# The linear attention of the second mixer, run under the projections of its softmax attention

**Profiler page.** The page is one execution under the profiler, slowest core; times in us unless marked ns, Lnnn a source line. Parts: engine busy times, 40 slices in busy tenths (PEclk is TensorE's granted clock), DMA queues, the critical chain, the costliest instruction groups (busy, mean ns, idle before and its releaser), DMA issues.

```text
span 2757.8 us, 35963 instructions
## 1 busy us (share of the span) xinstructions
PE 2525.2 (92%) x15146; PEld 2189.3 (79%) x15146; DVE 1606.2 (58%) x2233; ACT 996.0 (36%) x1224; POOL 81.4 (3%) x116
## 2 busy tenths in 40 slices
PE   3998878998998999998998977999998988999997
PEld 3998647998997869988997746788887846788886
DVE  6886175876877175445552143547994044647995
ACT  2332143334332132223331131436772022436773
POOL 0000000000000004320000000000000000000000
PEclk9999979999998999999999967899999999899999
DMA  7885303774774420004553400647994420646991
GB/s 306 319 317 183 115 23 148 286 269 162 296 283 177 153 77 1 1 1 153 207 191 123 145 2 0 244 183 283 370 356 173 145 76 1 243 184 264 371 370 48
DMA packets 47248, 499.77 MB, mean 181 GB/s; under 512 B 4968, under 2 KB 9448, under 8 KB 9840
## 3 DMA queue, kind: packets, MB, share of 16 engines
q1 hardware_dynamic: 42480, 490.52, 47.0%
q10 hardware_dynamic: 4608, 6.96, 0.8%
HBM read 496.40 MB, written 1.06 MB: 180 GB/s over the span
## 4 chain that ended last, share of the span: by engine, by line
PE 85%; DVE 9%; ACT 2%; DMA 1%; issue 1%; POOL 1%; ACTq 0%; DVEq 0%; POOLq 0%
PE PS L502 26%; PE PS L1052 23%; PE PS L546 13%; PE PS L467 2%; PE PS L893 2%; PE PS L815 2%; PE PS L802 2%; PE PS L811 1%; PE PS L1149 1%; PE PS L485 1%; DMA xT<-x_in 1%; PE PS L634 1%; POOL work L2361 1%; PE PS L599 1%; PE PS L1103 1%
## 5 line engine op out<-in xcount | busy, mean ns | idle before, releaser
L502 PE MATMUL PS<-x_part_hi,w_up_hi 128*128 128x256 f32 x1408 | 407.0, 289 | 31.6 <-DVE x_part_lo L1678 22.6
L502 PE MATMUL PS<-x_part_lo,w_up_hi 128*128 128x256 f32 x1408 | 403.4, 287 | 0.0
L502 PE MATMUL PS<-x_part_hi,w_up_lo 128*128 128x256 f32 x1408 | 403.1, 286 | 0.0
L2166 DVE TENSOR_TENSOR ring_low<-ring,m_w_up 128x2048 fp32r<-128x2048 f32 x128 | 293.0, 2291 | 133.1 <-ACT m_w_up L1485 133.1
L1485 ACT ACTIVATE m_w_up<-ring 128x2048 fp32r<-128x2048 f32 x128 | 245.3, 1916 | 186.1 <-PE PS L1052 186.1
L502 PEld LDWEIGHTS PS<-x_part_hi,w_up_hi 128*128 128x128 f32 x1408 | 275.1, 195 | 34.1 <-issue 24.1
L502 PEld LDWEIGHTS PS<-x_part_lo,w_up_hi 128*128 128x128 f32 x1408 | 275.4, 196 | 0.0
L502 PEld LDWEIGHTS PS<-x_part_hi,w_up_lo 128*128 128x128 f32 x1408 | 275.2, 195 | 0.0
L1052 PE MATMUL PS<-m_w_up,xg_hi 128*128 128x512 f32 x640 | 254.2, 397 | 3.9 <-DVE work L2180 3.9
L1052 PE MATMUL PS<-ring_low,xg_hi 128*128 128x512 f32 x640 | 253.5, 396 | 0.0
L1052 PE MATMUL PS<-m_w_up,xg_lo 128*128 128x512 f32 x640 | 252.6, 395 | 0.0
(11 more groups left out here) (451 smaller groups left out, 4446.3 us busy)
## 6 DMA issues: line engine op xcount, KB each, us to landing
ring<-stream SPq DMA_DIRECT2D x133, 2048.0 KB, 7.8
ring<-stream SPq DMA_DIRECT2D x88, 1536.0 KB, 6.5
work<-stream SPq DMA_DIRECT2D x48, 1024.0 KB, 8.2
hT<-stream SPq DMA_DIRECT2D x16, 1024.0 KB, 7.9
ring<-stream SPq DMA_DIRECT2D x3, 1152.0 KB, 5.5
const<-const_tables ACTq DMA_DIRECT2D x1, 2400.5 KB, 18.7
work<-bias_scratch ACTq DMA_DIRECT2D x2, 1024.0 KB, 10.4
xT<-x_in ACTq DMA_DIRECT2D x1, 1024.0 KB, 25.6
```

The lines of the kernel that those rows point to most:

```text
L502: last = mm(out, w[a][:, lo:lo + P], x[b][:, at:at + T], start=start and i == 0, stop=stop and i == 2, skip_group_check=skip)
L2166: tt_(ring_low[n][:, part], ring[n][:, part], m_w_up[g % 3][:, :].bitcast(F32), ALU.subtract).then_inc(S("up_split"), 1)
```

**Timings so far.**

- time, median of three runs: 2767.78 us (2764.78 to 2769.05)
- the profiled execution: time, span: 2759.62 us, 2757.8 us
- TensorE busy: 2525.2 us (92%)
- VectorE busy: 1606.2 us (58%)
- ScalarE busy: 996.0 us (36%)
- the chain of waits that ends last, by engine: TensorE 85%, VectorE 9%, ScalarE 2%, DMA 1%, issue 1%, GpSimd 1%
- `ab`: from about 1480 us to 1720 us: 
- eight tiles summed by a matrix of ones (L467, 16 instructions): 3.6 us

**Reference program.**

```python
def mixer_ab(h, w_in, gate_b, conv, head_norm, w_out, rel_bias):   # in short
    aq, ak, av, bq, bk, bv, bo, gates = split(h @ w_in)
    # A: causal, dilated softmax attention, 8 heads of 64, bias by distance
    a = softmax(aq @ ak.T + bias[distance] + mask) @ av
    # B: linear attention with an input and a forget gate, 4 heads of 128
    q, k = silu(causal_conv(bq)), silu(causal_conv(bk))
    logf = log_sigmoid(gates.forget); b = cumsum(logf)   # per block of 128 tokens
    D = b[t] - b[s] + gates.input[s] ; m = max(D, carried + b)
    S = exp(D - m) * (q @ k.T) / sqrt(128)
    num = S @ bv + exp(carried + b - m) * (q @ state)
    y = head_norm(num / max(|den|, exp(-m))) * sigmoid(bo)
    return concat(a, y) @ w_out
```

**Change tried.**

- `ab` projects the inputs of the linear attention first (pieces 3, gates, 4, 5, 6) and then those of the softmax attention (0, 1, 2). Each step of the linear attention stands on TensorE between two of these projections, its last transposes and the last product of VectorE (`linear_out`) within the softmax attention, at its fourth and fifth step. PSUM banks are dealt out anew.
- The row of the bias is written to DRAM once for each of 128 partitions (2 MB instead of 16 KB) and read back with a stride of 4095 values, so that each partition gets its own shift in the right order. The product with the reversal matrix is gone in `ab` and in `c`, with its constant; VectorE adds the mask in SBUF, not out of PSUM.
- The first two up tiles of `ffn1`, `ffn2` and `ffn3` are split at the end of the phase before (`EARLY_UP`), and in `ffn0` after the root of the norm.
- `hold` issues multiplications of constants whose result nobody reads, on TensorE before some waits: 7 behind the sums of each layer norm of the second model, 7 before the first up product of a feed-forward, 12, 14, 12 and 27 around the first model's mixers, 13 at the start of `ab`, and 5 in each mixture of experts.
- ScalarE calls a root on one spare value at the start of every norm. The last norm of the first model hands over its result by quarters, and `ab` starts on the first.

```diff
@@ -81,7 +81,8 @@
     p += cols("rwkv_r", [512] * 2) + [("rwkv_lora1", 8 * 288)] + cols("rwkv_k", [512] * 2)
     p += [("rwkv_lora2", 4096)] + cols("rwkv_v", [512] * 2)
     p += cols("rwkv_out", [512] * 2) + with_ada("ffn3")
-    p += cols("ab_in", [512] * 6) + [("ab_in.6", 8 * 512), ("ab_gates", 8 * 8)] + cols("ab_out", [512] * 2)
+    p += [("ab_in.3", 4096), ("ab_gates", 8 * 8)] + [(f"ab_in.{i}", 4096) for i in (4, 5, 6, 0, 1, 2)]
+    p += cols("ab_out", [512] * 2)
     p += [("router0", 160)] + [(f"mu0.{q}", 4096) for q in range(PAIRS)]
     p += cols("c_in", [512] * 5) + [("c_gates", 8 * 24)]
     p += [("cmp_w1.0", 4096), ("cmp_w1.1", 4096), ("cmp_w1.2", 4096), ("cmp_w1.3", 4096), ("cmp_w2", 512)]
...
@@ -459,6 +462,11 @@
                 sem, value = arrived(name)
                 pe.wait_ge(sem, value)
 
+            def hold(b, n):
+
+                for i in range(n):
+                    mm(bank(b, T), ones, const[:, 0:T], start=True, stop=True)
+
             def sums(parts, at=0, name="ss_ready", each=None):
 
                 for i, ap in enumerate(parts):
...
                     return last
 
                 def up(j, wait_w):
+                    if j == 0:
+                        hold(6, 7)
                     pe.wait_ge(S("up_split"), wait_w)
                     if j == 0:
                         for k in range(KT):
...
@@ -604,6 +615,8 @@
                 for step in range(n + ATT_DEEP):
                     if step < n:
                         scores(step)
+                    if beside and step == 3:
+                        beside()
                     if 0 <= step - 3 < n:
                         turn(step - 3)
                     if 0 <= step - 4:
...
@@ -666,6 +681,7 @@
                 line.next("rot_read")
                 mm(bank(4, T, 0, 64, 96), rot, W(M_KR, T, 64, 96), start=True,
                    stop=True).then_inc(S("rot_ready"), 1)
+                hold(6, 27)
                 line.next("qk_ready")
                 attention("mla")
                 pe.wait_ge(S("att_out"), 16)
...
@@ -896,57 +913,50 @@
                         last = row_bias(o, bias[0], bias[1], n)
                 return last
 
-            def flip_bias(at, landed):
-
-                pe.wait_ge(S("bias_in"), landed)
-                for b in range(6):
-                    last = mm(bank(b), C("flip"), W(at + b * 512, 512), start=True, stop=True)
-                last.then_inc(S("bias_flipped"), 1)
-                line.next("bias_used")
-
             def ab():
-                pe.wait_ge(S("x_ready"), XR["ab"])
+                ready = x_bank("ab")
+                hold(6, 13)
+                ready(0)
                 mm(bank(7, 512, 0, 0, 8), V("rel_bias", 0, 8, 32), C("dist", 32), start=True,
                    stop=True).then_inc(S("bias_ready"), 1)
-                for i in range(7):
-                    name = f"ab_in.{i}"
-                    take(name)
-                    if i == 3:
-                        pe.wait_ge(S("bias_copied"), 1)
-                    if i >= 4:
-                        pe.wait_ge(S("ab_copied"), i - 3)
-                    if i in (2, 5):
-                        by_token(name, (2 * i) % 8, 0, 512).then_inc(slot_free, 1)
-                    else:
-                        project(name, i, x3, range((4 * i) % 16, (4 * i) % 16 + 4))
+                take("ab_in.3")
+                project("ab_in.3", 3, x3, range(0, 4), bank_ready=ready)
                 take("ab_gates")
-                pe.wait_ge(S("ab_copied"), 4)
                 by_token("ab_gates", 6, 0, 8, 8, 8, ("ab_gate_b", 0)).then_inc(slot_free, 1)
-                pe.wait_ge(S("ab_copied"), 7)
-                flip_bias(A_BM, 32)
-                attention("ab")
+                take("ab_in.4")
+                project("ab_in.4", 4, x3, range(4, 8))
 
                 def ls(at, n, hi=P):
                     return W(A_LS + at, n, 0, hi)
+                pe.wait_ge(S("bias_copied"), 1)
                 line.next("lin_fed")
                 lf = ls(16, 8)
-                mm(bank(6, 8), C("incl"), lf, start=True, stop=True)
-                mm(bank(6, 8, 8), ones, lf, start=True, stop=True).then_inc(S("cumsum_ready"), 1)
+                mm(bank(7, 8), C("incl"), lf, start=True, stop=True)
+                mm(bank(7, 8, 8), ones, lf, start=True, stop=True).then_inc(S("cumsum_ready"), 1)
+                take("ab_in.5")
+                by_token("ab_in.5", 4, 0, 512).then_inc(slot_free, 1)
                 line.next("lin_fed")
                 dd = ls(256, 1024)
                 for tt in range(2):
-                    last = mm(bank(7 if tt else 2), ones, dd[:, tt * 512:(tt + 1) * 512], start=True, stop=True)
+                    last = mm(bank(6 + tt), ones, dd[:, tt * 512:(tt + 1) * 512], start=True, stop=True)
                 last.then_inc(S("rowbc_ready"), 1)
+                take("ab_in.6")
+                pe.wait_ge(S("ab_copied"), 1)
+                project("ab_in.6", 6, x3, range(0, 4))
                 pe.wait_ge(S("bqk_ready"), 1)
                 q, k = tiles(W(A_BQ, 1024)), tiles(W(A_BK, 1024))
                 for tt in range(2):
                     for h in range(4):
-                        last = mm(bank(tt, P, h * P), q[:, h, tt * P:(tt + 1) * P], k[:, h, tt * P:(tt + 1) * P],
+                        last = mm(bank(2 + tt, P, h * P), q[:, h, tt * P:(tt + 1) * P], k[:, h, tt * P:(tt + 1) * P],
                                   start=True, stop=True)
                 last.then_inc(S("lqk_ready"), 1)
+                pe.wait_ge(S("ab_copied"), 3)
                 for h in range(4):
-                    last = nc.tensor.transpose(bank(3, P, h * P), k[:, h, 0:P], ident)
+                    last = nc.tensor.transpose(bank(4, P, h * P), k[:, h, 0:P], ident)
                 last.then_inc(S("ktok_ready"), 1)
+                take("ab_in.0")
+                pe.wait_ge(S("stab_ready"), 1)
+                project("ab_in.0", 0, x3, range(12, 16))
                 line.next("lin_fed", 2)
                 ss, st = ls(1280, 1024), ls(2304, 1024)
                 for i in range(8):
...
-                        last = nc.tensor.transpose(bank(4 + h // 2, P, (h % 2) * T + tt * P),
-                                                   hh[:, (4 * tt + h) * P:(4 * tt + h + 1) * P], ident)
-                last.then_inc(S("lout_ready"), 1)
+                take("ab_in.2")
+                pe.wait_ge(S("ab_copied"), 5)
+                by_token("ab_in.2", 6, 0, 512).then_inc(slot_free, 1)
+
+                def linear_out():
+                    line.next("lin_fed")
+                    pe.wait_ge(S("ab_copied"), 7)
+                    hh = ls(4352, 1024)
+                    for tt in range(2):
+                        for h in range(4):
+                            last = nc.tensor.transpose(bank(6 + h // 2, P, (h % 2) * T + tt * P),
+                                                       hh[:, (4 * tt + h) * P:(4 * tt + h + 1) * P], ident)
+                    last.then_inc(S("lout_ready"), 1)
+                pe.wait_ge(S("ab_copied"), 6)
+                attention("ab", linear_out)
                 line.next("mix_ready")
                 pe.wait_ge(S("att_out"), 24)
                 out_proj("ab_out", tiles(W(A_Y, U)))
...
@@ -1170,7 +1192,6 @@
                 last.then_inc(slot_free, 1)
                 pe.wait_ge(S("cmp_copied"), 1)
                 pe.wait_ge(S("c_copied"), 6)
-                flip_bias(C_BM, 64)
                 attention("c")
                 pe.wait_ge(S("att_out"), 32)
                 out_proj("c_out", tiles(W(C_O, U)))
...
 
-            def first_up(tag):
-
-                i, base = INDEX[f"{tag}.0"], SW[tag][1]
-                act.wait_ge(slot_full[i % RING], 16 * (i // RING + 1))
-                if base:
-                    act.wait_ge(S("gu_ready"), base - 1)
-                fn(w_up[0][0][:, :], ring[i % RING][:, 0:2048], ACT.Copy).then_inc(S("up_rounded"), 1)
+            def up_high(tag, j):
+
+                base = SW[tag][1]
+                sem, value = arrived(f"{tag}.{j}")
+                act.wait_ge(sem, value)
+                if base + j >= 2:
+                    act.wait_ge(S("gu_ready"), base + j - 1)
...
+
+                fn(spare[:, 0:1], C("eps")[:, 0:1], ACT.Sqrt)
 
             def rms(ph):
+                sqrt_table()
                 for q in range(4):
...
+                        up_high(EARLY_UP[tag], j - n + 1)
 
             def attention(phase):
                 items, base, ev0 = ITEMS[phase], IT0[phase], EV0[phase]
...
                 fn(W(M_V, 2 * D), PS[:, 0:4, :].rearrange("p b t -> p (b t)"), ACT.Copy).then_inc(S("v_copied"), 1)
                 attention("mla")
+                for j in range(2):
+                    up_high(EARLY_UP["mla"], j)
 
             BODY = {"mla": mla}
             def head_sqrt(scale, bias):
...
@@ -1415,41 +1443,41 @@
 
                 dst = W(at, 8 * ATT).rearrange("p (h c) -> p h c", c=ATT)
```

(133 more changed lines are left out.)

84 lines of the change are left out of this document (41 added, 43 removed).

**Effect.** Faster: a run takes 3.3% less time than it did.

The changed kernel took 2675.35 us (median of 4 runs, 2671.76 to 2685.34), the kernel before 2767.82 us: 92 us less, a ratio of 0.9673 (95% interval 0.9645 to 0.9702). Its profiled execution has a span of 2675.9 us, 81.9 us less than the 2757.8 us of before; a table by stage can only split these 81.9 us.

The account below looks back on a forecast made before the run. The prediction took TensorE to bound the kernel nearly everywhere, with the change acting where it is idle or slow. Its terms, 32 + 10 + 8 + 12 + 5 + 8 + 5 + 3 = 83 us, gave 2685 us, between 2650 and 2722.

Parts of the forecast that it names:

- the clock in the softmax attention: Softmax attention of `ab`, 31 us busy at clock 0.64: with no idle stretch ahead of it, 8 us back.
- the start by quarters: Start of the mixer `ab` by quarters: takes most of a wait of 7.0 us, 5 us.
- the idle multiplications: In waits such as one of 12.2 us: raise the clock afterwards, but some overrun the waits; 5 us net.
- the root and the norms: In the norms: the root called ahead and the smaller steps give 3 us.
- The linear attention under projections: In `ab`: of 45 us only the products stay, some 13 us at full clock; removes about 32 us.
- The bias product and the addition of its mask: Both, 6.3 and 3.4 us, leave the chain in `ab`: 10 us, and 8 us more in the other mixer.
- The early tiles: First up tile, 1.9 and 2.3 us in the chain before a feed-forward, split earlier for three: 12 us.
- The rival: Slow or stream-disturbing bias store holds up TensorE 80 us or more, holds cost 15: 2780 us; chance of slower 0.03.
- Nothing was given back behind the mixer: In the phase after `ab`: TensorE is full and the ring filled before it, so nothing gives the gains back.

**Why the prediction was right or wrong.**

The main cause: the linear attention of the second model's first mixer was a chain of small steps over three engines with nothing beside it, and it now runs under projections. The mixer's stage fell from 229.9 to 180.8 us. TensorE's idle time in it fell by 29.4 us and its granted clock rose from 0.84 to 0.97. With the new order and the bias reads alone, without idle multiplications or early tiles, the kernel was already 57.3 us faster than before, of 92 in all; with the bias reads alone it was 16.5 us faster, so the reorder is worth 40.8, to within some 6 us.

The forecast was 83 us less, 2685 us; measured were 92 less, 2675.35 us, inside the forecast range of 2650 to 2722. The main mechanism was right. Of the single terms three were mis-sized: the clock in the softmax attention and the start by quarters too high, the idle multiplications too low; a fourth, the root and the norms, doesn't show. That the total came so near is in part luck. Point by point:

- **The linear attention under projections, forecast 32 us**: of 45 us only its products were to stay, 13 us at full clock. This held. Before, 45.2 us lay between the softmax attention and the output projection; in the changed kernel its products take some 13 us of TensorE, which waits 4.1 us for one of their inputs. Some 28 us are gone.
- **The softmax attention at a better clock, forecast 8 us.** This term was too high: it took 28.1 us before at a clock of 0.57 and 23.5 us in the changed kernel at 0.93, 4.6 us less. And it isn't a sure gain of the order. With the new order and the bias reads alone the attention still took 28.6 us at 0.64. That 32 and 8 make the 40 us which the reorder is worth is thus chance: in that run this term gave nothing, and the output projection (27.9 us instead of 30.5), an earlier start of the mixer (a wait of 5.4 us instead of 7.0) and the mask of the bias (next point) stood in for it. Kept in the old order, with its waits merely filled with idle multiplications, the stage lost 12.6 us by the clock alone; it came from the linear attention (39.0 us instead of 45.2) and the output projection (27.9 instead of 30.5) and hardly from the softmax attention (27.4 instead of 28.1).
- **The bias product and the addition of its mask, forecast 10 us here and 8 in the other mixer.** Before, 10.6 us passed from the start of the product to the first scores of the attention; in the changed kernel the scores follow the last projection at once. With the shifted reads alone, in the old order, this stage lost only 6.3 us, since the addition still stands ahead of the attention; under the new order it has time beside projections. The other mixer lost 10.4 us, where the chain had 10.2 us of product and mask; there the 8 us were an analogy.
- **The early tiles, forecast 12 us, and 3 for the root and the norms.** With these alone the kernel was 11.9 us faster, and the three feed-forwards 12.5 us shorter in the trace, 4.2 us each: the 1.9 and 2.3 us of the two splits. The 3 us on top don't show. The forecast overlooked that `ffn0`, whose tile is now split behind the reciprocal, pays for it: 261.6 us instead of 259.2, with one split of 2.3 us new in the chain. How much the root alone gives was not run.
- **The start by quarters, forecast 5 us of a wait of 7.0.** In the changed kernel without idle multiplications that wait is 3.8 us, so 3.2 us were gained. The 13 idle multiplications put there are 5.6 us long, outlast the wait by 1.8 us, and make what depends on the bias later. With them the stage took 180.8 us, without them 176.9.
- **The idle multiplications, forecast 5 us net.** This term was too small: without them the changed kernel took 2691.82 us, so they are worth about 16 us (7 to 26 by the intervals). The forecast looked at the first model's mixers, where the waits are long. There they bring little: the stage with a wait of 12.2 us took 185.0 us without them and 183.1 with them. A likely reason, not tested, is that VectorE and not TensorE sets the length of that stretch. They bring most where several short waits follow one another ahead of dense work, in the layer norm and the routing before the experts: 6.8 us in `moe1`, where the clock of the first 87.5 us was 0.96 instead of 0.84, and 2.6 to 4.4 us in `moe0`.
- **The rival: a store of 2 MB out of 8 partitions so slow, or so much in the way of the weight stream, that it holds up TensorE.** It was slow: it took 49.7 us. But what depends on it is needed only after three projections, some 47 us of work, and TensorE waited 4.1 us; for the weight stream it did not wait in this stage. When VectorE no longer waited for the store, the kernel took 2673.32 us, no difference that can be told from 2675.35.
- **Nothing was given back behind the mixer**, as forecast: the next stage, `moe0`, took 405.9 us before and 403.2 after, and 406.9 with the new order and the bias reads alone, no more than single traces vary by.

The parts add up within the noise: mixer and bias reads 57.3, early tiles 11.9 and idle multiplications 16 make 85 to 86 us of 92. The 6 to 7 us that are left lie within the interval of the ratio, which is 8 us wide to either side.

TensorE ran at one of two rates. In the kernel before, the products of the sums over the tiles, 128x128 by 128x256, started 0.43 us after one another, instruction by instruction, at 1709.2 to 1711.8 us, behind short waits in a layer norm, where the granted clock was 0.50; the idle multiplications of the same shape, two instructions each, took 0.22 us for each instruction in the changed kernel at a granted clock of 1.00. The Trainium skill names the two under "TensorE: Matmul & The Clock Gate", "What's actually happening": 1.2 GHz when the array has been idle, 2.4 GHz when it has been busy. The factor of two agrees.

**What to carry to other kernels.**

A chain of small steps over several engines is best laid under large independent products, one step between two of them, in the order of the weight stream too; filling its waits with idle products gives back only the clock, here 12.6 of the 49.1 us that the stage gained in all. Sizing a gain of this kind takes both numbers of the stage, its idle time and its granted clock; a gain that rests on the clock alone can be there in one execution and missing in the next. Idle products pay where short waits stand ahead of dense work and where they end before the wait does; each place should be measured by itself, since the same kernel had a stage in which they were worth 6.8 us and one that they made 3.9 us longer. A step that is moved off one path should be looked for on the others: the split left the path of three feed-forwards and came into that of the fourth, `ffn0`, which became 2.4 us longer.

**What was not expected of the hardware.**

- A store of 2 MB from 8 partitions to 128 places each took 49.7 us, 42 GB/s; a load of 2 MB over 128 partitions in the same kernel 7.8 us. The Trainium skill, "DMA: Bandwidth & Descriptors", under "Why a DMA increments its semaphore by 16 and not by 1", says that the number of DMA engines is the largest up to 16 that divides the slowest dimension of both access patterns; that dimension is 8 here, which gives 8 engines of 16 as an estimate from that page. No run here counts them, and half the engines would explain a factor of two, not of six. No run varies the number of partitions, so the rest stays open.
- The stage of the recurrent mixer took 397.4 us in the trace of before, 404.5 us in that of the kernel before with idle multiplications in the waits of `ab`, and 401.1 and 401.6 in those of the bias reads alone and of the new order with the bias reads, although none of these three changes touches it. Its granted clock was 0.96 in the first of these traces and 0.94 in the second:

```profile
869.80:1267.10 397.30, 370.21 (x2562) 324.02 (x2561) 187.75 (x298) 81.82 (x129) 81.23 (x112) 0.96 0.13 46
```

```profile
871.90:1276.40 404.50, 377.99 (x2563) 329.31 (x2562) 187.69 (x298) 81.85 (x129) 81.36 (x112) 0.94 0.12 45
```

  A difference of a few microseconds between two single traces thus need not be an effect of a change; the 4.4 us that the changed kernel's trace has more in this stage may be of that kind. The two traces also show less than the medians for a plain reason: the profiled execution of before took 2759.62 us, 8.2 below its median, that of the changed kernel 2677.69 us, 2.3 above. That is the difference between 81.9 and 92 us.
- The softmax attention of `ab`, with the same instructions and behind the same dense projections, took 28.6 us at a granted clock of 0.64 in the traces of two kernels with the new order and 23.1 and 23.5 us at 1.00 and 0.93 in two others. One of each pair had idle multiplications at the start of the mixer and one had none, so these don't decide it.
